# Retention's query and key projected first and turned by DMA, the first norm's root applied at evictions

## The chip, the cores and the metric

The kernel runs on one NeuronCore of a Trainium2 chip. The core has a matrix engine (PE, with its weight loads PEld), a vector engine (DVE), a scalar engine (ACT), a general engine (POOL), and a queue engine (SP), which here issues the loads of weights. All of them run side by side and meet at semaphores. The metric is the device time of one execution in microseconds, and less is better.

## The reference

One decoder layer on 256 tokens of 1024 channels, in float32. Only the first third matters for the change:

```python
h = rms_norm(x, attn_norm)                    # x * rsqrt(mean(x*x) + eps) * gain, one root per token
q_r, k_r, v_r, g_r, q_m, k_m, v_m = split(h @ w_in)
qr = rotary(heads(q_r, 4), pos)               # x1*cos - x2*sin, x1*sin + x2*cos; halves of 64 of 128 channels
kr = rotary(heads(k_r, 4), pos) * 128 ** -0.5
o_r = retention_chunkwise(qr, kr, heads(v_r, 4))          # (qr kr^T * decay) v, 4 heads
o_r = head_group_norm(o_r) * silu(g_r)
o_m = moba_attention(rms_norm(q_m), rms_norm(k_m), v_m)   # here plain causal softmax, 8 heads of 128
gates = sigmoid(h @ w_gate + b_gate)
x = x + (gate_ret * (o_r @ w_ret_o) + gate_moba * (o_m @ w_moba_o)) @ w_out
```

A second norm, an up-projection with a causal convolution of width 3, a gated SiLU and a down-projection follow.

## The kernel before, in words

Weights come as 1 MB halves, numbered n in the order of use: `weights[n]` is 128 x 2048 float32, two halves make one block of 512 output columns. Block b has the halves 2b and 2b+1. Each matrix product is made of three fp32r products: a high part (a rounded copy, made by ACT, L892 or in quarters L898) and a low part (what is left, a subtraction by DVE, L1181 or L1187) of the weights, times a high and a low part of the activations: high by high, high by low, low by high. There are four slots for raw halves and four for split pairs. SP loads half n when the low part of half n-4 is made (L404); ACT makes the high part of half n when half n-4 is used up; DVE makes the low part; PE waits for it (`lo_ready`). "Split n" below is the pair of these two.

Blocks have two forms. In token form (`token_block`, L577 to L579) 128 tokens of activations are stationary and 512 weight columns move: 48 matmuls of 128x512 a block, and the result has tokens on partitions. In channel form (`channel_block`, L638 to L640) 128 weight columns are stationary and the 256 tokens move: 96 matmuls of 128x256, and the result has channels on partitions.

The blocks run in this order before: V_R0 and V_R1 together, their quarters interleaved while x and the weights arrive (`value_products`, L582); Q_R and K_R in channel form; G_R0; the retention scores (L688); G_R1; the retention products (L695); Q_M0 to V_M1 of the attention; then gates and output projections, GATE_R0, RET_O0, GATE_M0, GATE_R1, RET_O1, MOBA_O0, GATE_M1, MOBA_O1; the output block, the up blocks in a loop, the down blocks.

The first norm's root is one number per token (`inv_x`, by POOL). The first four blocks multiply x times gain without the root. For the values it is applied where ACT and DVE read the PSUM banks (L931, L1277). For the rotation PE lays the roots out as a row (`inv_rows`, L671), DVE multiplies the cosine and sine tables by it (L1201); and DVE makes the normalised activations for all later blocks (`normalise`, L1208), which ACT and DVE split into `h_hi` and `h_lo` (L946, L1218). DVE rotates in channel form, where the halves of a head lie on other partitions (`rotate`, L1247 to L1249, and the sums, L1256).

Each engine's program is written out by hand. DVE and ACT go through the blocks in order: `first[b]`, split 2b+4, `second[b]`, split 2b+5, then some blocks' extra work. On ACT, `first[GATE_R0]` is the second group's exponentials (`exps(1)`, L1006), and split 28 follows it.

An array with tokens on partitions is turned into channels on partitions in three steps: POOL copies its 32-bit words into two planes of 16 bits (L483), SP issues DMA transposes of the planes (L369), and DVE or ACT joins the planes again (L1332, `join_words`). SP issues these between the loads, at fixed places: GATE_TURNS, for the retention gates G_R0 and G_R1, stand behind loads 16 and 18.

Of the kernel before, what the change touches and what calls it, by code (L numbers as in the profile page):

```python
# [42 lines left out]
for _name, _count in (("inv_row", 1), ("ret_scores", 4), ("ret_out", 4), ("scores0", 4), ("scores1", 4),  # L43
                      ("moba_out0", 2), ("moba_out1", 2), ("merged_t1", 1), ("norm_sums", 1)):
    UNITS[_name] = (sum(c for _, c in UNITS.values()), _count)
# [12 lines left out]
def hybrid_layer(nc, x, x_chan0, x_chan1, x_chan2, x_chan3, weights, gate_bias_in, cols, ident_in, mask_in, rotary_in, decay_in, out):  # L58
# [9 lines left out]
    with ExitStack() as ctx:  # L68
# [41 lines left out]
        cos_t = area[:, 0:256]  # L110
        sin_t = area[:, 256:512]
        rotary = area[:, 0:512]
        decay = area[:, 512:2048]
        ret_t = area[:, 0:2048].rearrange("p (k s) -> p k s", k=KT)
        qr_t = area[:, 2048:3072].rearrange("p (h s) -> p h s", h=RET_HEADS)
        kr_t = area[:, 3072:4096].rearrange("p (h s) -> p h s", h=RET_HEADS)
# [12 lines left out]
        xg_hi, xg_lo = a_hi[:, 0:KT, :], a_lo[:, 0:KT, :]  # L129
# [7 lines left out]
        hn_t = area[:, 2048:4096].rearrange("p (k s) -> p k s", k=KT)  # L137
# [51 lines left out]
        hn_ready = sem("hn_ready")  # L189
# [17 lines left out]
        h_hi_ready = sem("h_hi_ready")  # L207
        h_ready = sem("h_ready")
        rot_ready = sem("rot_ready")
        v_hi_ready = sem("v_hi_ready")  # L210
# [83 lines left out]
        def value_bank(b, t):  # L294

            return (bank[6 + t] if b == V_R0 else block_bank(b, t))[:, :]
# [12 lines left out]
        def _(sp):  # L309
# [56 lines left out]
            def turn_gates(q):  # L366
                for t in range(NT):
# [31 lines left out]
            GATE_TURNS = {2 * G_R0 + 8: 0, 2 * G_R1 + 8: 1}  # L399
# [48 lines left out]
        def _(pool):  # L448
# [28 lines left out]
            for t in range(NT):  # L477
                pool.wait_ge(sums_x[t], 1)
                inv_sqrt(inv_x[:, t:t + 1], ss_x[:, t:t + 1], 1.0 / D, 1).then_inc(inv_x_ready, 1)
            for q in range(2):  # L480
# [76 lines left out]
        def _(pe):  # L557
            mm = nc.tensor.matmul

            def wait_bank_free(b):  # L560
                if b > Q_R:
# [20 lines left out]
            def value_products(k):  # L582

                for b in (V_R0, V_R1):
                    n, kk = 2 * (k // 4) + b, k % 4
                    hi, lo = (w[:, 512 * kk:512 * kk + 512] for w in w_parts(n))
                    if b == V_R0:
                        pe.wait_ge(xg_hi_ready, k + 1)
                    pe.wait_ge(piece_hi, 2 * k + b + 1)
                    for t in range(NT):  # L590
                        mm(value_bank(b, t), xg_hi[:, k, P * t:P * t + P], hi, start=(k == 0), stop=False)  # L591
                    if b == V_R0:
                        pe.wait_ge(xg_lo_ready, k + 1)
                    for t in range(NT):
                        mm(value_bank(b, t), xg_lo[:, k, P * t:P * t + P], hi, start=False, stop=False)  # L595
# [4 lines left out]
                    for t in range(NT):  # L600
                        ins = mm(value_bank(b, t), xg_hi[:, k, P * t:P * t + P], lo, start=False, stop=(k == KT - 1))
# [3 lines left out]
            def token_block(b, s=(h_hi, h_lo), between=None):  # L605
                for h in range(2):
                    n = 2 * b + h
                    pe.wait_ge(lo_ready, n + 1)
                    if b == G_R0:
                        pe.wait_ge(h_ready, h + 1)  # L610
# [34 lines left out]
            def channel_block(b, r_hi, r_lo):  # L645
                for h in range(2):
                    n = 2 * b + h
                    pe.wait_ge(lo_ready, n + 1)
                    if h == 0:
                        wait_bank_free(b)  # L650
                    channel_half([block_bank(b, 0), block_bank(b, 1)], n, n % SLOTS, r_hi, r_lo, h)\
                        .then_inc(half_used, 1)

            def transposes(name, j, pieces):
                o = start_unit(name, j)
# [15 lines left out]
            def inv_rows():  # L671

                pe.wait_ge(ident_loaded, 16)
                pe.wait_ge(inv_x_ready, NT)
# [992 lines left out]
```

## Time and profile before

| | |
|---|---|
| Median of 3 runs | 450.97 us (449.1 to 451.45) |
| Profiled execution | 449.58 us, its span 447.8 us |
| PE / DVE / ACT / POOL busy | 443.7 / 349.0 / 297.2 / 116.4 us |
| DMA | 101.03 MB, 226 GB/s on average |
| Granted TensorE clock | 1.000 over the span |

Busy time of PE counts a matmul from its start to its modelled end, and consecutive matmuls overlap; what one costs in a row of many is the distance from start to start, which the timeline shows.

### The profile page before, as it was taken

The page shows a single profiled execution, that of the slowest core. Times are in us where ns is not written, and L with a number is a line of the kernel's source. Part 1 is how long each engine was busy: PE and PEld are TensorE (multiplying, and loading weights), DVE is VectorE, ACT ScalarE, POOL GpSimd, SP SyncE. Part 2 cuts the span into 40 slices and gives each one's busy share as a digit, 9 for nine tenths or more (in the row PEclk, how much of TensorE's full clock was granted, in tenths as well). Part 3 has the DMA queues.
Part 4 walks back from the last instruction along what each step waited for, and adds up shares of the span by engine and source line. Part 5 has one row for each costly group of instructions (what it writes and reads, how often), then busy time and mean ns, then how long its engine had stood idle before and what let it go on. Part 6 is the DMA issues. An engine that isn't in the chain of part 4 may idle for free.

```text
span 447.8 us, 5770 instructions
## 1 busy us (share of the span) xinstructions
PE 443.7 (99%) x2189; PEld 376.1 (84%) x2189; DVE 349.0 (78%) x409; ACT 297.2 (66%) x388; POOL 116.4 (26%) x76
## 2 busy tenths in 40 slices
PE   8999999999999999999999999999999999999997
PEld 6899988888888888788888998888888888888886
DVE  5789994876689959985596674789999999996623
ACT  6784453155996857374346557699999999967440
POOL 0100011499470024020120012633333333630000
DMA  8997648557999584976468644898888788854702
GB/s 279 422 417 267 239 187 236 136 177 206 250 287 288 220 201 146 293 248 275 189 215 230 244 181 164 246 219 247 237 237 244 239 250 238 250 157 181 187 1 94
DMA packets 69256, 101.03 MB, mean 226 GB/s; under 512 B 55536, under 2 KB 56432, under 8 KB 59888
## 3 DMA queue, kind: packets, MB, share of 16 engines
q1 hardware_dynamic: 68912, 99.67, 72.2%
q0 software_dynamic: 320, 1.05, 0.7%
q8 instruction: 14, 0.23, 0.2%
q14 instruction: 10, 0.08, 0.1%
HBM read 86.29 MB, written 1.05 MB: 195 GB/s over the span
## 4 chain that ended last, share of the span: by engine, by line
PE 98%; DMA 1%; ACT 0%; issue 0%; DVE 0%; SPq 0%
PE bank L577 12%; PE bank L578 12%; PE bank L579 12%; PE bank L830 8%; PE bank L828 8%; PE bank L829 8%; PE bank L872 4%; PE bank L875 4%; PE bank L873 4%; PE bank L640 3%; PE bank L638 3%; PE bank L639 3%; PE bank L591 2%; PE bank L595 2%; PE bank L624 2%; PE bank L626 2%
## 5 line engine op out<-in xcount | busy, mean ns | idle before, releaser
L1181 DVE TENSOR_TENSOR w_pair<-w_raw,w_pair 128x2048 fp32r<-128x2048 f32 x73 | 176.6, 2438 | 35.0 <-ACT w_pair L892 34.6
L892 ACT ACTIVATE w_pair<-w_raw 128x2048 fp32r<-128x2048 f32 x73 | 139.0, 1921 | 38.9 <-PE bank L579 16.2
L577 PE MATMUL bank<-w_pair,h_hi 128*128 128x512 f32 x192 | 75.2, 392 | 0.0
L578 PE MATMUL bank<-w_pair,h_hi 128*128 128x512 f32 x192 | 74.7, 389 | 0.0
L579 PE MATMUL bank<-w_pair,h_lo 128*128 128x512 f32 x192 | 74.7, 389 | 0.0
L828 PE MATMUL bank<-w_pair,h_hi 128*128 128x512 f32 x160 | 62.2, 389 | 0.0
L829 PE MATMUL bank<-w_pair,h_hi 128*128 128x512 f32 x160 | 62.2, 389 | 0.0
L830 PE MATMUL bank<-w_pair,h_lo 128*128 128x512 f32 x160 | 62.2, 389 | 0.0
L1547 DVE SCALAR_TENSOR_TENSOR area<-area,col 128x256 f32<-128x256 f32 x88 | 47.0, 585 | 3.7 <-ACT area L1123 2.8
L577 PEld LDWEIGHTS bank<-w_pair,h_hi 128*128 128x128 f32 x192 | 36.1, 188 | 7.8 <-DVE w_pair L1181 0.4
L579 PEld LDWEIGHTS bank<-w_pair,h_lo 128*128 128x128 f32 x192 | 36.0, 188 | 7.6
L578 PEld LDWEIGHTS bank<-w_pair,h_hi 128*128 128x128 f32 x192 | 36.0, 188 | 7.2
L638 PE MATMUL bank<-a_hi,w_pair 128*128 128x256 f32 x128 | 35.8, 280 | 0.0
L639 PE MATMUL bank<-a_lo,w_pair 128*128 128x256 f32 x128 | 35.7, 279 | 0.0
L640 PE MATMUL bank<-a_hi,w_pair 128*128 128x256 f32 x128 | 35.7, 279 | 0.0
L829 PEld LDWEIGHTS bank<-w_pair,h_hi 128*128 128x128 f32 x160 | 30.0, 188 | 6.3
L830 PEld LDWEIGHTS bank<-w_pair,h_lo 128*128 128x128 f32 x160 | 30.0, 188 | 6.3
L828 PEld LDWEIGHTS bank<-w_pair,h_hi 128*128 128x128 f32 x160 | 30.0, 188 | 6.1
L544 POOL COPY ys<-ys 128x1024 uint16<-128x1024 uint16 x12 | 24.6, 2046 | 38.1 <-ACT ys L1058 38.1
L872 PE MATMUL bank<-w_pair,a_hi 128*128 128x512 f32 x80 | 31.1, 389 | 0.0
L873 PE MATMUL bank<-w_pair,a_hi 128*128 128x512 f32 x80 | 31.1, 389 | 0.0
L544 POOL COPY area<-ys 128x1024 uint16<-128x1024 uint16 x10 | 21.5, 2148 | 30.2 <-ACT ys L1058 30.2
(186 smaller groups left out, 793.5 us busy)
## 6 DMA issues: line engine op xcount, KB each, us to landing
w_raw<-weights_dram SPq DMA_DIRECT2D x73, 1024.0 KB, 5.7
w_raw<-weights_dram SPq DMA_DIRECT2D x8, 256.0 KB, 4.5
w_raw<-weights_dram SPq DMA_DIRECT2D x4, 512.0 KB, 8.5
ys<-x_dram SPq DMA_DIRECT2D x2, 512.0 KB, 8.5
area<-decay_dram SPq DMA_DIRECT2D x1, 768.0 KB, 9.1
out_dram<-ys SPq DMA_DIRECT2D x3, 256.0 KB, 2.0
xs<-x_chan_dram SPq DMA_DIRECT2D x1, 512.0 KB, 6.1
xs<-gate_bias_dram SPq DMA_DIRECT2D x2, 256.0 KB, 5.7
```

Source lines behind the costliest of these rows:

```text
L577: mm(o, s_hi, hi[:, kk, :], start=(first and kk == 0), stop=False)
L578: mm(o, s_hi, lo[:, kk, :], start=False, stop=False)
L579: ins = mm(o, s_lo, hi[:, kk, :], start=False, stop=(last and kk == 3))
L638: mm(o, s_hi, r_hi[:, k, :], start=(k == 0 and m % 2 == 0), stop=False)
L639: mm(o, s_hi, r_lo[:, k, :], start=False, stop=False)
L640: ins = mm(o, s_lo, r_hi[:, k, :], start=False, stop=(k == KT - 1 and m % 2 == 1))
L828: mm(o, s_hi, hi[:, kk, :], start=(k == 0), stop=False)
L829: mm(o, s_hi, lo[:, kk, :], start=False, stop=False)
L830: ins = mm(o, s_lo, hi[:, kk, :], start=False, stop=(k == KT - 1))
L872: mm(bank[4 + 2 * t + c][:, :], s_hi, hi[:, kk, c, :], start=(k == 0), stop=False)
L892: A(w_parts(n, r)[0], raw[r][:, :], ACT.Copy).then_inc(hi_ready, 1)
L1181: tt(lo, raw[r][:, :], hi.bitcast(f32), ALU.subtract).then_inc(lo_ready, 1)
```

## The change

The order of blocks becomes Q_R and K_R first, interleaved as the values were; then V_R0, V_R1, in token form like all later blocks up to the output block; the rest stays. Query and key are rotated by DVE in token form, with the root as the scalar operand, then split into planes by POOL, turned by four DMA transposes on SP behind loads 10 and 11, and joined by ACT (`rot_join`). K comes first in all three steps.

All blocks before the output multiply x times gain without the root (`h_hi` and `h_lo` hold it from the start); the root is applied at each eviction, as ACT's scale or as the scalar of a `scalar_tensor_tensor`, where a copy or a `tensor_tensor` of the same size stood. `inv_rows`, `scale_tables`, `normalise`, `h_high` and `h_low` go.

The gate turns of G_R0 stand behind load 17 and wait for the retention scores (their target is now the keys' place), those of G_R1 wait for the split retention scores. On ACT `exps(1)` moves behind split 28's high part.

```diff
-(V_R0, V_R1, Q_R, K_R, G_R0, G_R1, Q_M0, Q_M1, K_M0, K_M1, V_M0, V_M1,
+(Q_R, K_R, V_R0, V_R1, G_R0, G_R1, Q_M0, Q_M1, K_M0, K_M1, V_M0, V_M1,
-CHANNEL_BLOCKS = (Q_R, K_R, OUT0, OUT1)
+CHANNEL_BLOCKS = (OUT0, OUT1)
...
-        xg_hi, xg_lo = a_hi[:, 0:KT, :], a_lo[:, 0:KT, :]
+        xg_hi, xg_lo = h_hi, h_lo
...
             def turn_gates(q):
+                if q == 0:
+                    sp.wait_ge(unit_made, unit("ret_scores", RET_HEADS - 1) + 1)
+                else:
+                    sp.wait_ge(ret_p_split, RET_HEADS)
...
-            GATE_TURNS = {2 * G_R0 + 8: 0, 2 * G_R1 + 8: 1}
+            def turn_rotated(q):
+                for t in range(NT):
+                    sp.wait_ge(rot_planes_ready, 2 * q + t + 1)
+                    sp.dma_start(rot_turned[q][t].rearrange("p (b s) -> p b s", s=P), rot_planes[q][t], transpose=True)\
+                        .then_inc(rot_was_turned[q][t], 16)
+
+            ROT_TURNS = {2 * V_R0 + 6: 0, 2 * V_R0 + 7: 1}
+            GATE_TURNS = {2 * G_R0 + 9: 0, 2 * G_R1 + 8: 1}
...
+                if n in ROT_TURNS:
+                    turn_rotated(ROT_TURNS[n])
...
             for q in range(2):
                 for t in range(NT):
+                    pool.wait_ge(rot_ready, 2 * q + t + 1)
+                    nc.gpsimd.tensor_copy(rot_planes[q][t].rearrange("p (w c) -> p w c", w=2),
+                                          rot_tok[q][:, t].bitcast(u16).rearrange("p (c w) -> p w c", w=2))\
+                        .then_inc(rot_planes_ready, 1)
...
             for k in range(KT):
-                value_products(k)
-                if k == 6:
-                    inv_rows()
-            channel_block(Q_R, xg_hi, xg_lo)
-            channel_block(K_R, xg_hi, xg_lo)
+                first_products(k)
+            token_block(V_R0)
+            token_block(V_R1)
             token_block(G_R0)
...
+            def rot_join(q):
+                act.wait_ge(rot_planes_ready, 2 * q + NT)
+                for t in range(NT):
+                    act.wait_ge(rot_was_turned[q][t], 16)
+                    join_words((kr_t, qr_t)[q][:, :, P * t:P * t + P],
+                               rot_turned[q][t].rearrange("p (w h s) -> p w h s", w=2, s=P)).then_inc(rot_joined, 1)
...
-                    A(gate_tok[b - G_R0][:, t], block_bank(b, t)[:, :], ACT.Silu).then_inc(bank_read[b % 2], 1)
+                    A(gate_tok[b - G_R0][:, t], block_bank(b, t)[:, :], ACT.Silu, scale=inv_x[:, t:t + 1]).then_inc(bank_read[b % 2], 1)
...
-                GATE_R0: lambda: sigmoid_gates(GATE_R0), GATE_M0: lambda: sigmoid_gates(GATE_M0),
+                GATE_R0: lambda: (exps(1), sigmoid_gates(GATE_R0)), GATE_M0: lambda: sigmoid_gates(GATE_M0),
...
+                if b in (V_R0, V_R1):
+                    rot_join(b - V_R0)
...
             def rotate(b):
...
+                q, half = (K_R, Q_R).index(b), RET_QK // 2
+                dve.wait_ge(half_used, b + 3)
+                dve.wait_ge(inv_x_ready, NT)
+                dve.wait_ge(rotary_loaded, 16)
...
+                    stt(out=dst, in0=ps, scalar=inv, in1=spread(cos_row[:, t]), op0=ALU.mult, op1=ALU.mult)
+                    stt(out=sine[:, :, 0:half], in0=ps[:, :, half:RET_QK], scalar=inv, in1=spread(sin_row[:, t, 0:half]),
+                        op0=ALU.mult, op1=ALU.mult)
+                    stt(out=sine[:, :, half:RET_QK], in0=ps[:, :, 0:half], scalar=inv,
+                        in1=spread(sin_row[:, t, half:RET_QK]), op0=ALU.mult, op1=ALU.mult).then_inc(bank_read[b % 2], 1)
+                    wait_bank_read(dve, b, t)
+                    tt(dst, dst, sine, ALU.add).then_inc(rot_ready, 1)
...
-                    tt(qn[:, q % 2, t].rearrange("p (h d) -> p h d", h=4),
...
+                    stt(out=qn[:, q % 2, t].rearrange("p (h d) -> p h d", h=4),
...
-                V_R1: lambda: (ret_values_low(V_R0), ret_values_low(V_R1)),
-                Q_R: lambda: rotate(Q_R), K_R: lambda: (rotate(K_R), rotate_sums(K_R)),
+                K_R: lambda: rotate(K_R), V_R0: lambda: (rotate(Q_R), ret_values_low(V_R0)),
+                V_R1: lambda: ret_values_low(V_R1), G_R0: decays, G_R1: group_stats,
...
-                V_R0: lambda: (scale_tables(), normalise()), V_R1: h_low,
```

On DVE, from split 4 on, the program before stands so (`a_lo<-bank` are the low parts of the values, `area<-xs` the normalised activations, `h_lo` their low parts, L1247 to L1249 the start of the query's rotation):

```order
L1181 TENSOR_TENSOR w_pair<-w_raw,w_pair 128x2048
L1201 TENSOR_TENSOR area<-area,bank 128x256 x2
L1208 SCALAR_TENSOR_TENSOR area<-xs,bank 128x256 x8
L1181 TENSOR_TENSOR w_pair<-w_raw,w_pair 128x2048
L1277 SCALAR_TENSOR_TENSOR a_lo<-bank,inv_x,a_hi 128x512 x4
L1181 TENSOR_TENSOR w_pair<-w_raw,w_pair 128x2048
L1218 TENSOR_TENSOR h_lo<-area,h_hi 128x1024 x2
L1181 TENSOR_TENSOR w_pair<-w_raw,w_pair 128x2048
L1247 TENSOR_TENSOR area<-bank,area 128x512
L1248 TENSOR_TENSOR ys<-bank,area 64x512
```

The same place on DVE in the changed program (L1180 is the split, L1217 to L1223 one token tile's rotation, which comes twice for the key, then twice for the query):

```order
L1180 TENSOR_TENSOR w_pair<-w_raw,w_pair 128x2048 x2
L1217 SCALAR_TENSOR_TENSOR ys<-bank,inv_x,area 128x512
L1218 SCALAR_TENSOR_TENSOR area<-bank,inv_x,area 128x4x64
L1220 SCALAR_TENSOR_TENSOR area<-bank,inv_x,area 128x4x64
L1223 TENSOR_TENSOR ys<-ys,area 128x512
...
L1180 TENSOR_TENSOR w_pair<-w_raw,w_pair 128x2048 x2
...
L1243 SCALAR_TENSOR_TENSOR a_lo<-bank,inv_x,a_hi 128x512 x2
L1180 TENSOR_TENSOR w_pair<-w_raw,w_pair 128x2048 x2
```

The splits 4 and 5 now stand together ahead of the key's rotation, 6 and 7 between the key's and the query's, and 8 and 9 behind the query's rotation and the first values.

On SP, the loads of weights (L405 before) and the transposes, from load 8 on, before:

```order
L405 DMA w_raw<-weights_dram 128x2048 x9
L369 DMA_TRANSPOSE area<-area 128x8x128 x2
L405 DMA w_raw<-weights_dram 128x2048 x2
L369 DMA_TRANSPOSE xs<-area 128x8x128 x2
```

and in the changed program (L418 are the loads, L408 the rotated arrays, L375 the gates):

```order
L418 DMA w_raw<-weights_dram 128x2048 x3
L408 DMA_TRANSPOSE ys<-xs 128x8x128 x2
L418 DMA w_raw<-weights_dram 128x2048
L408 DMA_TRANSPOSE ys<-xs 128x8x128 x2
L418 DMA w_raw<-weights_dram 128x2048 x6
L375 DMA_TRANSPOSE area<-area 128x8x128 x2
```

Two pairs of transposes have come in around load 11, and the first gates' pair has moved behind one more load.

On ACT, from the last of the first group's exponentials (L1006, of `xs`) on, before (`w_pair` is a high part of weights, `ys` the second group):

```order
L1006 ACTIVATE xs,row_sum<-xs,neg_max 128x256
L892 ACTIVATE w_pair<-w_raw 128x2048
L1006 ACTIVATE ys,row_sum<-ys,neg_max 128x128
...
L892 ACTIVATE w_pair<-w_raw 128x2048
L977 ACT_TABLE_LOAD
```

and changed:

```order
L1004 ACTIVATE xs,row_sum<-xs,neg_max 128x256
L891 ACTIVATE w_pair<-w_raw 128x2048 x2
L1004 ACTIVATE ys,row_sum<-ys,neg_max 128x128
...
L975 ACT_TABLE_LOAD
```

The high part of split 28 has moved from behind the second group's exponentials to ahead of them.

## Rows read from the trace of the kernel before

**Rows 1.** The page: engines' busy time, chain of waits, two matmul groups.
```profile
PE 443.7 (99%) x2189; PEld 376.1 (84%) x2189; DVE 349.0 (78%) x409; ACT 297.2 (66%) x388; POOL 116.4 (26%) x76
...
PE 98%; DMA 1%; ACT 0%; issue 0%; DVE 0%; SPq 0%
...
L577 PE MATMUL bank<-w_pair,h_hi 128*128 128x512 f32 x192 | 75.2, 392 | 0.0
...
L638 PE MATMUL bank<-a_hi,w_pair 128*128 128x256 f32 x128 | 35.8, 280 | 0.0
```

**Rows 2.** Timeline, PE: start us, length us, engine, line, operation; three block starts.
```profile
27.86 0.28 PE L638 MATMUL bank<-a_hi,w_pair 128*128 128x256 f32 x1
...
50.26 0.40 PE L577 MATMUL bank<-w_pair,h_hi 128*128 128x512 f32 x1
...
61.17 0.60 PE L688 MATMUL bank<-area 128*128 128x256 f32 x2
```

**Rows 3.** Timeline, PE, around the root's row (L677, between these two).
```profile
24.20 0.61 PE L601 MATMUL bank<-w_pair,a_hi 128*128 128x512 f32 x2
...
25.02 0.71 PE L591 MATMUL bank<-w_pair,a_hi 128*128 128x512 f32 x2
```

**Rows 4.** Timeline, DVE and ACT, 24 to 43 us: splits, values, rotation.
```profile
24.18 2.29 DVE L1181 TENSOR_TENSOR w_pair<-w_raw,w_pair 128x2048 fp32r<-128x2048 f32 x1 [1.60 <-ACT w_pair L892]
25.39 1.92 ACT L892 ACTIVATE w_pair<-w_raw 128x2048 fp32r<-128x2048 f32 x1 [1.23 <-DMA w_raw<-weights_dram]
27.17 3.22 DVE L1208 SCALAR_TENSOR_TENSOR area<-xs,bank 128x256 f32<-128x256 f32 x8
30.32 2.28 DVE L1181 TENSOR_TENSOR w_pair<-w_raw,w_pair 128x2048 fp32r<-128x2048 f32 x1
32.52 2.72 DVE L1277 SCALAR_TENSOR_TENSOR a_lo<-bank,inv_x,a_hi 128x512 fp32r<-128x512 f32 x4
41.95 0.68 DVE L1247 TENSOR_TENSOR area<-bank,area 128x512 f32<-128x512 f32 x1
```

**Rows 5.** Turning by the load queue: SP and POOL timelines, issues, the join's instructions.
```profile
67.15 5.14 SPq L369 DMA_TRANSPOSE area<-area  x2
...
area<-area SPq DMA_TRANSPOSE x24, 5.8
...
62.03 2.02 POOL L483 COPY area<-area 128x1024 uint16<-128x1024 uint16 x2 [42.38 <-ACT area L962]
173.33 3.47 POOL L515 COPY area<-ys 128x1536 uint16<-128x1536 uint16 x1 [0.66 <-DVE ys L1372]
...
L1113 ACT ACTIVATE area<-area x22: 1349/1378/1400, 289.8 to 402.7; 128x1024 uint16<-128x1024 uint16 x22
```

**Rows 6.** Timeline, ACT, DVE and PE, around the second exponentials, 162 to 189 us.
```profile
162.21 0.40 ACT L1006 ACTIVATE ys<-ys,neg_max 128x128 f32<-128x128 f32 x1 [6.64 <-DVE neg_max L1363]
165.74 1.90 ACT L892 ACTIVATE w_pair<-w_raw 128x2048 fp32r<-128x2048 f32 x1
167.68 2.29 DVE L1181 TENSOR_TENSOR w_pair<-w_raw,w_pair 128x2048 fp32r<-128x2048 f32 x1 [5.50 <-ACT w_pair L892]
173.19 2.28 DVE L1181 TENSOR_TENSOR w_pair<-w_raw,w_pair 128x2048 fp32r<-128x2048 f32 x1
180.04 4.49 DVE L1181 TENSOR_TENSOR w_pair<-w_raw,w_pair 128x2048 fp32r<-128x2048 f32 x2
182.00 0.39 PE L579 MATMUL bank<-w_pair,h_lo 128*128 128x512 f32 x1
182.39 0.50 PE L577 MATMUL bank<-w_pair,h_hi 128*128 128x512 f32 x1
187.05 1.22 DVE L1394 TENSOR_TENSOR a_lo<-area,a_hi 128x1024 fp32r<-128x1024 f32 x1
187.73 0.39 PE L579 MATMUL bank<-w_pair,h_lo 128*128 128x512 f32 x1
188.37 0.36 PE L695 MATMUL bank<-a_hi 128*128 128x256 f32 x1 [0.25 <-issue]
```

More of the change, by code:

```diff
@@ L292, in block_bank, with first_bank @@
             return bank[2 * (b % 2) + j]
-        def value_bank(b, t):
-            return (bank[6 + t] if b == V_R0 else block_bank(b, t))[:, :]
+        def first_bank(b, t):
+            return (bank[6 + t] if b == Q_R else block_bank(b, t))[:, :]
         def w_parts(n, r=None):
@@ L560, in wait_bank_free @@
             def wait_bank_free(b):
-                if b > Q_R:
+                if b > V_R0:
                     wait_bank_read(pe, b - 2, 1)
@@ L580, in token_half, with first_products @@
                 return ins
-            def value_products(k):
-                for b in (V_R0, V_R1):
+            def first_products(k):
+                for b in (Q_R, K_R):
                     n, kk = 2 * (k // 4) + b, k % 4
                     hi, lo = (w[:, 512 * kk:512 * kk + 512] for w in w_parts(n))
-                    if b == V_R0:
+                    if b == Q_R:
                         pe.wait_ge(xg_hi_ready, k + 1)
@@ L906, in _ @@
                     xg_high(k)
-                    for b in (V_R0, V_R1):
+                    for b in (Q_R, K_R):
                         split_quarter(2 * (k // 4) + b, k % 4)
@@ L1224, in _ @@
                     xg_low(k)
-                    for b in (V_R0, V_R1):
-                        if (k, b) == (4, V_R1):
+                    for b in (Q_R, K_R):
+                        if (k, b) == (4, K_R):
                             dve.wait_ge(warm_done, 1)
                         split_quarter(2 * (k // 4) + b, k % 4)
-            def rotated(b):
-                return (qr_t if b == Q_R else kr_t)
-            def sine_parts(j):
-                return ys[:, 512 * j:512 * j + 512].rearrange("p (h s) -> p h s", h=2)
@@ L1251, in rotate_sums @@
-            def rotate_sums(b):
-                for j in range(2):
-                    wait_bank_read(dve, b, j)
-                    dst = rotated(b)[:, 2 * j:2 * j + 2, :]
-                    tt(dst, dst, sine_parts(j), ALU.add).then_inc(rot_ready, 1)
-                dve.wait_ge(rot_ready, 2 * (b - Q_R) + 2)
+                q, half = (K_R, Q_R).index(b), RET_QK // 2
+                dve.wait_ge(half_used, b + 3)
+                dve.wait_ge(inv_x_ready, NT)
+                dve.wait_ge(rotary_loaded, 16)
@@ new lines, in spread @@
+                def spread(row):
+                    return row.unsqueeze(1).broadcast_to([P, RET_HEADS, row.shape[1]])
+                for t in range(NT):
+                    ps, dst, sine = (part.rearrange("p (h d) -> p h d", h=RET_HEADS)
+                                     for part in (first_bank(b, t), rot_tok[q][:, t], rot_sine[q][:, t]))
+                    inv = inv_x[:, t:t + 1]
+                    stt(out=dst, in0=ps, scalar=inv, in1=spread(cos_row[:, t]), op0=ALU.mult, op1=ALU.mult)
[5 more added lines that the diff above has]
+                    tt(dst, dst, sine, ALU.add).then_inc(rot_ready, 1)
```

151 lines of the change are left out of this document (50 added, 101 removed).

## Prediction

> **What bounds the kernel now.** I read the page first. PE is busy 443.7 of 447.8 us and carries 98% of the chain that ended last [rows 1]; every other engine has idle time that costs nothing. So only two things can move the end: the time that PE needs for its row of matmuls, and the moments at which PE has to wait. The page's mean lengths must not be used for the first: 392 ns and 280 ns [rows 1] are lengths of matmuls that overlap. I went to PE's timeline and took distances from start to start. The two channel blocks Q_R and K_R begin at 27.86 and end where G_R0 begins, at 50.26 [rows 2]: 192 matmuls of 256 columns in 22.40 us, 0.117 each. G_R0, a token block, runs to the scores at 61.17 [rows 2]: 48 matmuls of 512 columns in 10.91 us, 0.227 each. For the second I looked at the two places late in the attention part where a matmul starts later than that [rows 6]. For what could make new waits I read DVE's and ACT's timelines behind the first blocks [rows 4] and the steps of an array turned by DMA [rows 5].
>
> **The change part by part.**
>
> *Form of the first four blocks.* The interleaved first pair keeps its 96 matmuls of 512 columns, now for query and key. The other pair changes from 192 matmuls in 22.40 us to 96 at 0.227, 21.82 us. Gain 0.58.
>
> *The root's row.* Two matmuls that start at 24.20 take 0.45 at this pace, so the next pair was due at 24.65; the row of roots pushed it to 25.02, and that pair took 0.71 in place of 0.61 [rows 3]. Gain 0.37 + 0.10 = 0.47, and V_R0 can start at 27.86 - 0.47 = 27.39, V_R1 at 38.30, G_R0 at 49.21, the scores at 60.12.
>
> The Trainium skill (TensorE: Matmul & The Clock Gate, Back-to-back issue gap) gives 81 ns per matmul at 128 columns and 131 ns at 512 in a stream. By it, with an estimate of 98 ns at 256 columns, two blocks would drop from 18.8 to 12.6 us, a gain of 6.2. This trace does not agree: it shows 227 ns at 512.
>
> *Work of DVE.* Its row ahead of G_R0 loses the tables' scaling, the eight instructions of 3.22 us that made normalised activations, their low parts, and the old rotation; it gets a rotation by token tile. Prices: 512 columns out of PSUM with a scalar 2.72 / 4 = 0.68, 256 columns 3.22 / 8 = 0.40, the sum 0.68 as a plain product of 512 [rows 4]. A tile is 0.68 + 2 x 0.40 + 0.68 = 2.16, an array of two tiles with waits ahead of the sums 4.5. The 256-wide reads are strided and no row shows that form; they cost from 0.40 to 0.68 (the wider row), which makes an array 4.5 to 5.6. I take 4.5, by the row of their size. Chain: low part 4 ends at 26.47; high part 5 ends at 27.31, low part 5 at 29.6 (PE wants it at 32.8); key rotated 34.1; low part 6 at 36.4 (wanted 38.30), low part 7 at 38.7 (wanted 43.8), plus 1.0 for a POOL copy in between (below), 39.7; query rotated 44.2; low values of V_R0, 2 x 0.68, 45.6; low part 8 at 47.9, wanted 49.21; low part 9 at 50.2, wanted 54.7. So nothing is late; the thinnest lead is 1.3 us, at G_R0. V_R0's low values also free its bank before. With the upper price this lead becomes a wait of 0.9.
>
> *Copies of POOL.* Four new ones, 1.0 us each where nothing is in their way [rows 5] (the first POOL row). The copy at 173.33 is half as long again, 1.5 by that pace, but took 3.47: it started as DVE's split of 173.19 to 175.47 ran, and got through after it [rows 5, 6]. So a copy can lie behind a split and then delay the next one by its own length. I count one such delay (the key's second tile, between splits 6 and 7), since the other three fall beside instructions that read PSUM; bounds are 0 and four, 4 us. The Trainium skill (SBUF — State Buffer, SBUF: two separate sides) says the same more sharply and speaks against this change: a POOL instruction and a DVE instruction with two SBUF inputs hold the pair of ports in turn, and the other is wholly blocked. The row agrees.
>
> *Turning on SP.* Load 10 follows low part 6, at 36.4; the key's second planes are there at 37.4; two transposes hold SP 5.14 us [rows 5], to 41.9. Load 11 waits behind them from 38.7 to 41.9, and is wanted by ACT only after V_R1, at 52: hidden. The query's planes come at about 45.3; its second transpose is issued by then, ends on SP at about 49, and lands, at 5.8 from the issue [rows 5], near 51. Load 12 goes at 49 in place of 47.9 and is wanted after 61: hidden. ACT cannot reach the query's join before V_R1's values and splits 10 and 11: 49.21 + 2 x 0.6 + 2 x 1.92 = 54.2, then two joins of 1.38 [rows 5], 57.0. PE wants them at 60.12: lead 3.1. The key's join at 44 to 47 waits on ACT with V_R1's values queued behind it, which are due at 49.21.
>
> *The root at evictions.* Scaled activations and three-operand instructions stand in for unscaled ones of the same size, 0.68 both ways on DVE [rows 4]: nothing. From -0.1 to +0.1 an eviction, with PE ahead by whole microseconds.
>
> *Split 28 ahead of the exponentials.* Before, DVE stood idle 5.50 us until the high part of 165.74 was made, since ACT did the exponentials from 162.21 first [rows 6]. Now low part 28 runs during the exponentials, and what follows on DVE starts when these end, near 165.8 in place of 169.97: some 3 to 4 us earlier from there on. Two waits of PE end with that row. Low part 30 ends at 182.33 (180.04 plus half of 4.49), and PE's matmul came 0.39 behind the last instead of 0.227, with 0.11 more on its own length: 0.27. The attention output waits for DVE's instruction that ends at 188.27: 188.37 - 187.73 - 0.227 = 0.41 [rows 6]. Both drop; next due there are the turned pairs' joins, which by the same shift end some 2 us ahead of PE. Gain 0.68; at least 0, if DMA landings hold the chain instead.
>
> Sum: 0.58 + 0.47 + 0.68 = 1.73. The profiled execution took 449.58, so 447.85. The median of three runs is 1.39 above that execution; on it the forecast is 449.2, 0.4% below. A difference of 0.5% (2.25 us) is about what a measurement of this kernel can tell from none.
>
> **Rivals.**
>
> 1. *The narrow blocks cost what the page's lengths say*: 192 x 0.280 = 53.8 against 96 x 0.392 = 37.6, a gain of 16.2 in place of 0.58, 434 us. For it are the page's means; against it are the start-to-start distances, which leave no room. 2%. By the figures of the Trainium skill's page on TensorE, named above, the time would be 443.6.
>
> 2. *The late waits stay*, because a pair turned by DMA and not the split ends them: gain 1.05, 449.9. For it: DVE's last instruction ahead of 188.37 depends on such pairs. Against: these are issued 3 us earlier too. 15%.
>
> 3. *The other executions hold more waits than the profiled one.* Three runs spread over 2.35 us. Leads of about 1.3 us, as low part 29's, which ends at 175.47 for a matmul half of a block (5.45) ahead of 182.23, become waits when a load lands late. Then a DVE that is 3 us earlier there gives back up to 1 us more: 448.2 or less, beyond 0.5% when over 0.5 us of the spread goes. 25%.
>
> 4. *DVE is late for G_R0*: one mechanism, four copies of POOL between DVE's two-input instructions in its fullest stretch. With all four in the way (3 us beyond the one counted) and the strided reads at the upper price (2 x 1.1), low part 8 ends at 53.1 and PE waits 3.9 us at G_R0: 453.1. It decides from 1.3 us of lateness; it makes the kernel slower than before from 3.0, and slower by 0.5% from 5.3. For it is the row of 3.47; against it, that most of the rotation reads PSUM. 12%, half of it near no change, and to it I add what I overlook in the new transposes.
>
> **How the numbers follow.** Forecast 46%, rivals 2%, 15%, 25%, 12%. The likeliest case alone spans 448.6 to 449.9. The range is 447.2 to 452.0: down to rival 3 with most of the spread gone, up to rival 4 with a wait of about 2.8. Faster by over 0.5%: 27% (rivals 1 and 3). Slower by over 0.5%: 8%. Within: 65%.
>
> **What would show it.** In the profile of the changed kernel: G_R0's first matmul near 49.2 and the scores near 60.1; no idle time of PE between 27 and 60; low part 8 ended about 1 us before G_R0; the query's joins ended before 60; the waits at 182 and 188 gone; and the rest of PE's row as long as before. A gap ahead of V_R1 or G_R0 would speak for rival 4, one ahead of the scores for a late turn. The forecast is wrong if the channel blocks' replacement shifts G_R0 by several microseconds either way, or if PE waits anywhere behind 190 where it did not before.

## The result, and the profile after

The changed kernel took 447.43 us (median of five runs, 447.05 to 447.54), the kernel before 449.72 in the same comparison (449.10 to 451.45). The ratio is 0.9943, 95% interval 0.9922 to 0.9964: 0.57% faster. The time lies inside the range; the sign forecast as likeliest, no measurable change, was wrong. The interval still holds the 0.4% of the forecast's sum, so this comparison alone doesn't show that the sum was too small; the second experiment does. The profiled execution took 447.43 with a span of 445.6 us, where the one before took 449.58 with 447.8: 2.15 less.

The page after, to hold beside [rows 1]: engines' busy time and the chain of waits.

```profile
PE 441.4 (99%) x2089; PEld 370.7 (83%) x2089; DVE 341.5 (77%) x397; ACT 304.0 (68%) x390; POOL 118.2 (27%) x80
...
PE 93%; DMA 4%; SPq 1%; DVE 1%; ACT 1%; issue 0%
```

PE lost 100 matmuls and 2.3 us of busy time; it still bounds the kernel. The chain now has 4% of DMA in it: it runs back past V_R0 into the load of split 4, as the next rows show.

PE's timeline after (columns as in [rows 2]): the end of the first pair of blocks, V_R0's start, the scores, and the start of the attention output.

```profile
26.26 0.61 PE L622 MATMUL bank<-w_pair,h_hi 128*128 128x512 f32 x2
26.99 0.50 PE L598 MATMUL bank<-w_pair,h_hi 128*128 128x512 f32 x1
...
59.77 0.60 PE L689 MATMUL bank<-area 128*128 128x256 f32 x2
...
186.03 0.39 PE L600 MATMUL bank<-w_pair,h_lo 128*128 128x512 f32 x1
186.26 0.28 PE L696 MATMUL bank<-a_hi 128*128 128x256 f32 x1
```

V_R0 was forecast at 27.39 and the scores at 60.12; both came some 0.4 us earlier, since the first products ran at full pace sooner in this execution (below). Two matmuls from 26.26 take 0.45, so V_R0 was due at 26.71 and waited 0.28, plus 0.11 on its own length, for low part 4. From 26.99 to 59.77 are 32.78 us for 144 matmuls, 0.228 each: no wait. The attention output follows its predecessor by 0.23, where it had waited 0.41 [rows 6].

DVE's timeline after, 24 to 50 us, against [rows 4]: low part 4, the key's first tile, low parts 6 and 7, low parts 8 and 9 (x2: two in a row).

```profile
24.64 2.29 DVE L1180 TENSOR_TENSOR w_pair<-w_raw,w_pair 128x2048 fp32r<-128x2048 f32 x1 [1.61 <-ACT w_pair L891]
...
29.98 0.74 DVE L1217 SCALAR_TENSOR_TENSOR ys<-bank,inv_x,area 128x512 f32<-128x512 f32 x1
30.64 0.47 DVE L1218 SCALAR_TENSOR_TENSOR area<-bank,inv_x,area 128x256 f32<-128x256 f32 x1
31.04 0.47 DVE L1220 SCALAR_TENSOR_TENSOR area<-bank,inv_x,area 128x256 f32<-128x256 f32 x1
31.54 0.69 DVE L1223 TENSOR_TENSOR ys<-ys,area 128x512 f32<-128x512 f32 x1
...
34.32 5.33 DVE L1180 TENSOR_TENSOR w_pair<-w_raw,w_pair 128x2048 fp32r<-128x2048 f32 x2
...
45.23 4.48 DVE L1180 TENSOR_TENSOR w_pair<-w_raw,w_pair 128x2048 fp32r<-128x2048 f32 x2
```

The strided reads of 256 columns took 0.47 and followed each other by 0.40 and 0.50: an array came to 4.34, where 4.5 was taken. Splits 6 and 7 took 5.33 where 8 and 9 took 4.48, so one copy of POOL cost 0.85, where 1.0 was counted. Low part 8 ended at 45.23 + 2.24 = 47.47, forecast 47.9.

The turning after, against [rows 5]: POOL's copy of the key's second tile, SP's two pairs of transposes, ACT's joins of key and query.

```profile
34.47 3.04 POOL L498 COPY xs<-ys 128x1024 uint16<-128x1024 uint16 x1 [1.13 <-DVE ys L1223]
37.01 7.84 SPq L408 DMA_TRANSPOSE ys<-xs  x2
45.51 5.77 SPq L408 DMA_TRANSPOSE ys<-xs  x2
46.15 2.60 ACT L939 ACTIVATE area<-ys 128x1024 uint16<-128x1024 uint16 x2 [3.08 <-DMA ys<-xs]
53.85 2.59 ACT L939 ACTIVATE area<-ys 128x1024 uint16<-128x1024 uint16 x2
```

The transposes held SP 7.84 and 5.77 us, not 5.14, and ACT waited 3.08 for the key's. None of it reached PE: the key's joins ended at 48.75, forecast 47, and ACT's next work was due 0.33 us later; the query's ended at 56.44, forecast 57.0, wanted at 59.77.

ACT and DVE after, around the second exponentials, against [rows 6].

```profile
162.09 2.28 DVE L1180 TENSOR_TENSOR w_pair<-w_raw,w_pair 128x2048 fp32r<-128x2048 f32 x1
162.21 0.40 ACT L1004 ACTIVATE ys<-ys,neg_max 128x128 f32<-128x128 f32 x1 [5.19 <-DVE neg_max L1330]
176.24 4.50 DVE L1180 TENSOR_TENSOR w_pair<-w_raw,w_pair 128x2048 fp32r<-128x2048 f32 x2
184.22 1.21 DVE L1362 TENSOR_TENSOR a_lo<-area,a_hi 128x1024 fp32r<-128x1024 f32 x1
```

Low part 28 now runs beside the exponentials. Low parts 30 and 31 start at 176.24, not 180.04; the last instruction ahead of the attention output ends at 185.43, not 188.27. PE waits nowhere in between. The lead at the output is 0.83 us, not the 2 of the forecast: DVE now waits 1.42 us at 182.15 for turned pairs to land.

So the sum of the two profiled executions came out: 2.15 us of span against 1.73 forecast, and 0.4 of it is the earlier start of V_R0. What failed is how it was carried to the other executions.

### The profile page after: what moved, and what is told of

It reads as the page before. It is cut to its first block, busy times and chain, and to the rows that moved or that the text cites. A ratio compares the mean times of both kernels' runs of the same rounds, so it can differ in the third digit from the quotient of the medians.

```text
span 445.6 us, 5569 instructions
## 1 busy us (share of the span) xinstructions
PE 441.4 (99%) x2089; PEld 370.7 (83%) x2089; DVE 341.5 (77%) x397; ACT 304.0 (68%) x390; POOL 118.2 (27%) x80
## 3 DMA queue, kind: packets, MB, share of 16 engines
q0 software_dynamic: 320, 1.05, 0.7%
HBM read 86.29 MB, written 1.05 MB: 196 GB/s over the span
## 4 chain that ended last, share of the span: by engine, by line
PE 93%; DMA 4%; SPq 1%; DVE 1%; ACT 1%; issue 0%
PE bank L598 14%; PE bank L599 14%; PE bank L600 14%; PE bank L828 8%; PE bank L827 8%; PE bank L829 8%; PE bank L872 4%; PE bank L871 4%; PE bank L874 4%; DMA w_raw<-weights_dram 4%; PE bank L657 2%; PE bank L659 2%; PE bank L658 2%; PE bank L643 2%; PE bank L645 2%; PE bank L644 2%
## 5 line engine op out<-in xcount | busy, mean ns | idle before, releaser
L1180 DVE TENSOR_TENSOR w_pair<-w_raw,w_pair 128x2048 fp32r<-128x2048 f32 x73 | 176.9, 2443 | 37.5 <-ACT w_pair L891 37.3
L598 PE MATMUL bank<-w_pair,h_hi 128*128 128x512 f32 x224 | 87.7, 391 | 0.1
L600 PE MATMUL bank<-w_pair,h_lo 128*128 128x512 f32 x224 | 87.2, 389 | 0.0
L599 PE MATMUL bank<-w_pair,h_hi 128*128 128x512 f32 x224 | 87.2, 389 | 0.0
L829 PE MATMUL bank<-w_pair,h_lo 128*128 128x512 f32 x160 | 62.2, 389 | 0.0
L828 PE MATMUL bank<-w_pair,h_hi 128*128 128x512 f32 x160 | 62.2, 389 | 0.0
L827 PE MATMUL bank<-w_pair,h_hi 128*128 128x512 f32 x160 | 62.2, 389 | 0.0
L598 PEld LDWEIGHTS bank<-w_pair,h_hi 128*128 128x128 f32 x224 | 42.1, 188 | 9.2 <-DVE w_pair L1180 0.5
L600 PEld LDWEIGHTS bank<-w_pair,h_lo 128*128 128x128 f32 x224 | 42.0, 188 | 8.9
L599 PEld LDWEIGHTS bank<-w_pair,h_hi 128*128 128x128 f32 x224 | 42.1, 188 | 8.4
L827 PEld LDWEIGHTS bank<-w_pair,h_hi 128*128 128x128 f32 x160 | 30.0, 188 | 6.3
L829 PEld LDWEIGHTS bank<-w_pair,h_lo 128*128 128x128 f32 x160 | 30.0, 188 | 6.3
L828 PEld LDWEIGHTS bank<-w_pair,h_hi 128*128 128x128 f32 x160 | 30.0, 188 | 6.1
L1112 ACT ACTIVATE area<-area 128x1024 uint16<-128x1024 uint16 x22 | 28.7, 1376 | 0.0
L874 PE MATMUL bank<-w_pair,a_lo 128*128 128x512 f32 x80 | 24.6, 389 | 0.0
L967 ACT ACTIVATE a_hi<-bank,inv_x 128x128 fp32r<-128x128 f32 x32 | 11.3, 387 | 19.1 <-PE bank L600 19.1
```

The source lines that it names most:

```text
L598: mm(o, s_hi, hi[:, kk, :], start=(first and kk == 0), stop=False)
L599: mm(o, s_hi, lo[:, kk, :], start=False, stop=False)
L600: ins = mm(o, s_lo, hi[:, kk, :], start=False, stop=(last and kk == 3))
L827: mm(o, s_hi, hi[:, kk, :], start=(k == 0), stop=False)
L828: mm(o, s_hi, lo[:, kk, :], start=False, stop=False)
L829: ins = mm(o, s_lo, hi[:, kk, :], start=False, stop=(k == KT - 1))
```

## The experiments

Two theories stood against each other. A lead is the time by which a part is ready before PE wants it. *Lead theory*: most executions of the kernel before hold more late waits than the profiled one, split 28's move removes them all, and that is the gain beyond the sum. *Rival*: the form and the root's row are worth more than their rows said.

**The kernel before, unchanged.**

> The kernel before, unchanged, a second time, with a profile of its own. Theory A (executions of before differ because PE waits at thin leads between 165 and 195 us and in the head): times spread over 1.5 us or more again, and where this profile is longer than 447.8 us of span, the excess lies in PE's waits behind 170 us. Theory B (the spread lies outside the span, in the launch): the spans agree within 0.5 us and the times do not. Theory C (the head): PE's first product and the end of the first interleaved pair move by 0.5 us or more from execution to execution, because of landings.

Measured: 450.43 us (449.40 to 451.73, 12 runs), ratio 1.0002 (0.9986 to 1.0018). This profiled execution took 451.21, 1.63 more than the first. First the first one's DVE and POOL, where DVE makes the negated row maxima of the second group's scores (`neg_max`), which the exponentials wait for:

```profile
161.64 0.54 DVE L1363 TENSOR_SCALAR neg_max<-row_max 128x8 f32<-128x8 f32 x1
...
160.68 2.88 POOL L515 COPY area<-xs 128x1536 uint16<-128x1536 uint16 x2 [26.82 <-PE bank L720]
```

Then the same place in this one, and what PE met behind it (in brackets the idle time and what ended it):

```profile
160.66 2.88 POOL L515 COPY area<-xs 128x1536 uint16<-128x1536 uint16 x2 [26.34 <-PE bank L720]
162.08 1.48 DVE L1363 TENSOR_SCALAR neg_max<-row_max 128x8 f32<-128x8 f32 x1
169.06 2.29 DVE L1181 TENSOR_TENSOR w_pair<-w_raw,w_pair 128x2048 fp32r<-128x2048 f32 x1 [5.50 <-ACT w_pair L892]
...
182.25 0.39 PE L579 MATMUL bank<-w_pair,h_lo 128*128 128x512 f32 x1
183.77 0.50 PE L577 MATMUL bank<-w_pair,h_hi 128*128 128x512 f32 x1 [1.13 <-DVE w_pair L1181]
...
189.12 0.39 PE L579 MATMUL bank<-w_pair,h_lo 128*128 128x512 f32 x1
189.98 0.36 PE L695 MATMUL bank<-a_hi 128*128 128x256 f32 x1 [0.47 <-issue]
```

The negated maxima, 8 columns, came 0.44 us later than in the first execution. There they had ended with POOL's first copy, at 162.18; here they fell behind the second and ended at 163.56. So 0.44 of lateness became 1.38 on low part 28, and PE waited 1.40 at 182 and 0.63 at 189, with 0.20 at 171 in all 2.23 us, against 0.68 before. The 1.55 more of waits are nearly all of the 1.61 more of span. The 0.44 began with a landing: at 118 ACT waited 0.88 us for an array turned by DMA, 0.36 in the first execution, and DVE's row hung on it.

The Trainium skill (SBUF — State Buffer, SBUF: two separate sides) tells of a port pair that POOL and some of DVE's instructions lock against each other for a whole instruction. The prediction weighed it for the new copies alone; these rows agree with it at a copy that had been there all along.

**Split 28's move alone**, on the kernel before.

```diff
 # ACT, first:
-GATE_R0: lambda: exps(1), GATE_R1: ...
+GATE_R1: ...
 # ACT, second:
-GATE_R0: lambda: sigmoid_gates(GATE_R0), ...
+GATE_R0: lambda: (exps(1), sigmoid_gates(GATE_R0)), ...
```

> The kernel before with one thing changed: split 28's high part ahead of the second exponentials. The forecast's term: 0.68 us less than the profiled execution of before, 448.9, with the waits at 182 and 188 us gone and all else as it was. Theory A: over 1 us less than the median of before in this comparison, and the spread of its times falls below 0.7 us, since the thin leads were what differed. Theories B and C: the spread stays as before's.

Measured: 448.71 us (448.38 to 449.17, 11 runs), ratio 0.9971 (0.9959 to 0.9983): 1.30 (0.77 to 1.85) of the 450.01 that the kernel before took in this comparison, not 0.68. Its own PE rows at the attention output:

```profile
187.33 0.39 PE L579 MATMUL bank<-w_pair,h_lo 128*128 128x512 f32 x1
187.55 0.28 PE L695 MATMUL bank<-a_hi 128*128 128x256 f32 x1
```

No wait is left between 165 and 190, and the runs spread over 0.8 us where 31 of the kernel before spread over 3.4. In this comparison the move takes away the spread, not only the waits of one execution.

**Everything but that move**, the changed kernel with the exponentials ahead of split 28 (the diff above, backwards).

> The changed kernel with that one part undone: the second exponentials ahead of split 28's high part again. The forecast's term: 0.68 us over the changed kernel, 448.1, waits of 0.27 and 0.41 back near 180 and 186 us. Theory A: 1 us or more over it, with a spread of over 1 us. Theories B and C: 0.7 over it, spread as the changed kernel's (0.5).

Measured: 449.38 us (448.58 to 451.03, 12 runs), ratio 0.9989 (0.9976 to 1.0001). PE and DVE in it:

```profile
159.15 0.58 PE L598 MATMUL bank<-w_pair,a_hi 128*128 128x512 f32 x1
...
167.97 2.29 DVE L1180 TENSOR_TENSOR w_pair<-w_raw,w_pair 128x2048 fp32r<-128x2048 f32 x1 [5.50 <-ACT w_pair L891]
180.33 4.49 DVE L1180 TENSOR_TENSOR w_pair<-w_raw,w_pair 128x2048 fp32r<-128x2048 f32 x2
...
181.17 0.39 PE L600 MATMUL bank<-w_pair,h_lo 128*128 128x512 f32 x1
182.68 0.50 PE L598 MATMUL bank<-w_pair,h_hi 128*128 128x512 f32 x1 [1.12 <-DVE w_pair L1180]
```

PE is 1.12 us ahead of the profiled execution before, at the scores (60.05 against 61.17) and still at 159.15 (160.27). But DVE's row is not: low parts 30 and 31 start at 180.33, against 180.04. So PE waits 1.28 + 0.11 at 182 where it had waited 0.27, and the attention output starts at 188.42, against 188.37. In this execution the gain of the first blocks is gone by then; over the runs 450.01 - 449.38 = 0.63 of 1.05 is left, and the interval, from none to 1.08, holds none and all of it.

DVE's row is not late by chance here. Its maxima start 2.51 to 2.56 us behind PE's matmul of 159.15 in all nine profiles with the new blocks, this one among them; in the four with the old blocks it is 1.38 (the first profile), 1.83, 2.33 and 2.48. The rows point at the root at the evictions. In the attention's query and key blocks ACT squares the heads, eight instructions of 128x128 a block, ahead of the next high parts; before:

```profile
100.99 0.28 ACT L970 ACTIVATE a_hi<-bank 128x128 fp32r<-128x128 f32 x1 [5.09 <-PE bank L579]
...
103.00 3.78 ACT L892 ACTIVATE w_pair<-w_raw 128x2048 fp32r<-128x2048 f32 x2
```

and here, with the root as scale:

```profile
99.86 0.37 ACT L967 ACTIVATE a_hi<-bank,inv_x 128x128 fp32r<-128x128 f32 x1 [4.37 <-PE bank L600]
...
102.62 3.77 ACT L891 ACTIVATE w_pair<-w_raw 128x2048 fp32r<-128x2048 f32 x2
```

The eight take 2.76 us in place of 2.01, 0.34 each in place of 0.25. PE releases them 1.13 us earlier than before, and the high parts behind them, which DVE's splits wait for, start 0.38 earlier. No run changes the evictions alone, so this is read from rows and not shown by an experiment. By these rows PE's early gain is lost to the evictions, unless split 28's move hides them. Whether the times themselves add up, 1.30 and 0.63 against the 2.29 of the medians in the first comparison, the intervals don't tell. From this kernel to the changed one the ratio goes from 0.9989 to 0.9943, 2.1 us of 450 across two comparisons, and the profiled execution by 2.23.

**The root's row put back**, between the first products, in the changed kernel.

```diff
+                if k == 6:
+                    pe.wait_ge(ident_loaded, 16)
+                    pe.wait_ge(inv_x_ready, NT)
+                    for t in range(NT):
+                        mm(bank[4][:, P * t:P * t + P], inv_x[:, t:t + 1].broadcast_to([P, P]), ident[:, :],
+                           start=(t == 0), stop=(t == NT - 1))
```

> The changed kernel with the two matmuls that lay the roots out as a row put back behind the seventh pair of tiles, into a bank that nobody reads. The forecast's term: 0.47 us later from there to the end, 447.9. Rival: the changed kernel's PE waits about 0.4 us for split 4 right behind the first pair, and the two matmuls fill just this wait, so the end moves by 0.1 or less and the row's removal gave nothing by itself.

Measured: 448.22 us (447.52 to 448.51, seven runs), ratio 0.9959 (0.9942 to 0.9976). Its PE rows, to hold beside [rows 3]:

```profile
24.69 0.61 PE L747 MATMUL bank<-ident,inv_x 128*128 128x128 f32 x4
25.05 0.71 PE L612 MATMUL bank<-w_pair,h_hi 128*128 128x512 f32 x2
...
27.89 0.39 PE L598 MATMUL bank<-w_pair,h_hi 128*128 128x512 f32 x1
```

V_R0 starts 0.49 later than in the kernel of the last experiment (27.40), whose first products began the same way: the term of 0.47 holds there. In the profile after, where V_R0 waited for low part 4, most of it would have been hidden: with the row the first pair would have ended at 26.71 + 0.47 = 27.18, against a start of 26.99 that was 0.11 longer.

**The changed kernel again.**

> The changed kernel, unchanged, so that the others of this comparison stand beside it. 447.4, spread about 0.5 us. If the thin leads between 165 and 195 us were what made the executions of before differ, its profile has no wait of PE there.

Measured: 447.79 us (447.40 to 449.69, six runs), ratio 0.9935 (0.9910 to 0.9961), no wait between 165 and 190. Five of the six lie between 447.40 and 447.92; the result repeats.

**POOL's pair copies kept away from the maxima**, on the kernel before: are they what makes DVE late there?

```diff
             pool.wait_ge(unit_made, unit("scores1", 3) + 1)
+            pool.wait_ge(neg_max_ready, 2)
```

> The kernel before with one wait added: POOL's copies of the first group's probabilities begin only when DVE has made the second group's negated maxima. Theory D (these copies hold the pair of SBUF ports, DVE's small instruction for the maxima waits for whichever copy is under way, 0.54 us in one profile and 1.48 in the other, and the exponentials, split 28 and PE's waits behind move with it): the instruction takes 0.25 or less, the exponentials start by 161.9, PE waits at most 0.3 in all between 165 and 190, the times have a spread under 1 us around 449.2, that is 0.8 to 1.2 below the median of before. Rival: the instruction waits for something else (the last row maximum), stays over 0.5, and the spread of before stays.

Measured: 449.65 us (448.72 to 451.68, 12 runs), ratio 0.9969 (0.9949 to 0.9989). DVE, POOL and PE in it:

```profile
143.08 1.38 DVE L1325 COPY area<-xs 128x1024 uint16<-128x1024 uint16 x2 [0.36 <-DMA xs<-area]
...
162.30 0.17 DVE L1364 TENSOR_SCALAR neg_max<-row_max 128x8 f32<-128x8 f32 x1
162.59 2.88 POOL L516 COPY area<-xs 128x1536 uint16<-128x1536 uint16 x2 [28.50 <-DVE neg_max L1364]
...
182.69 0.50 PE L578 MATMUL bank<-w_pair,h_hi 128*128 128x512 f32 x1 [0.60 <-DVE w_pair L1182]
```

Without the copies beside them the maxima take 0.17; in the other twelve profiles they end 0.02 to 0.03 us behind the end of one of the copies. So the lock is shown: 0.37 us in one execution, 1.31 in the other. But DVE came to them 0.22 later still than in the second profile of the kernel before, after it had waited 0.36 for a transfer to land at 143, and PE waited 1.48 in all. The median fell by 1.37, but the spread stayed, at 3.0 us. The lock is one cause of the lateness, late landings are another; how often each acts is open.

**Low part 8 made twice, and three times**, in the changed kernel.

```diff
+                if isinstance(n, int) and n == 8:
+                    step(tt(lo, raw[r][:, :], hi.bitcast(f32), ALU.subtract))
                 tt(lo, raw[r][:, :], hi.bitcast(f32), ALU.subtract).then_inc(lo_ready, 1)
```

> The changed kernel with DVE making the low part of split 8 twice, 2.3 us of cover taken away ahead of G_R0. By the chain of the forecast (low part 8 ended 47.5 and was wanted 48.8) PE now waits 0.9 to 1.1 us at G_R0 and the kernel ends that much later, 448.4. Rival (a thin lead is made up elsewhere, or the cover was larger than the trace shows): under 0.3 us. Rival (later steps lose their cover too): 2 us or more.

> The changed kernel with the low part of split 8 made three times, so that it ends some 4.5 us later. Theory (low part 8 leads by 1.3 us, as the order of the changed kernel gave): TensorE waits about 3.2 us at G_R0 and the whole is 450.0 to 450.9, 3.0 less what the later splits give back; made twice it cost 0.8. Rival theory (the lead is much longer than the trace shows, as G_R0's first products read other columns): under 1.5 us, 447.6 to 449.

Measured: twice 448.62 us (447.96 to 450.05, seven runs), ratio 0.9954 (0.9931 to 0.9978), 0.83 above the changed kernel in the same comparison; three times 451.17 (449.90 to 454.67, 12 runs), ratio 1.0035 (1.0015 to 1.0056). The profiled execution with two shows no wait at G_R0: its first products were slow, V_R0 started at 29.30, and it took 449.61. So the 0.83 is a difference of medians without a trace behind it. PE at G_R0, with three:

```profile
49.02 0.39 PE L600 MATMUL bank<-w_pair,h_lo 128*128 128x512 f32 x1
52.05 0.50 PE L598 MATMUL bank<-w_pair,h_hi 128*128 128x512 f32 x1 [2.65 <-DVE w_pair L1183]
```

3.03 in place of 0.227, with 0.11 on its length: 2.91 us of waiting for 4.57 of delay, so the lead was 1.7 in this execution; the span is 2.93 above that of the repeated changed kernel, whose V_R0 starts at the same time. Nothing is given back later. Over the runs it cost more than that; five of the 12 show a mean granted clock of 0.992 to 0.996 and take 451.87 to 454.67, the other seven 449.90 to 451.61.

**Each copy of the rotation twice**, in the changed kernel.

```diff
+                    step(nc.gpsimd.tensor_copy(rot_planes[q][t].rearrange("p (w c) -> p w c", w=2),
+                                               rot_tok[q][:, t].bitcast(u16).rearrange("p (c w) -> p w c", w=2)))
```

> The changed kernel with each of POOL's four copies of the rotation made twice, so that the port that POOL shares with VectorE is held some 2 us longer for each array while VectorE splits. Theory of rival 4 (the copies are what can make G_R0's low part late): low part 8, which ends 1.3 us before TensorE wants it, is pushed by up to 2 times 1.0 us for each array; TensorE then waits 0 to 0.8 us at G_R0, and the time is 447.8 to 448.6. Rival theory (the copies' hold is short and VectorE takes it up in its idle time): no wait of TensorE at G_R0, low part 8 at most 1.2 us later, time as the changed kernel's, 447.4 to 447.8.

Measured: 448.45 us (447.82 to 448.80, six runs), ratio 0.9956 (0.9939 to 0.9972). DVE and PE in it:

```profile
46.60 5.31 DVE L1182 TENSOR_TENSOR w_pair<-w_raw,w_pair 128x2048 fp32r<-128x2048 f32 x2
...
49.03 0.39 PE L602 MATMUL bank<-w_pair,h_lo 128*128 128x512 f32 x1
49.76 0.50 PE L600 MATMUL bank<-w_pair,h_hi 128*128 128x512 f32 x1 [0.34 <-DVE w_pair L1182]
```

Low parts 8 and 9 begin 1.37 later than in the changed kernel (1.16 of it are two of the rotation's sums, 1.27 in place of 0.69 each, beside copies), and one of them loses another 0.83 to a copy; PE waits 0.50 + 0.11 at G_R0, and the span is 0.64 above that of the repeated changed kernel, whose V_R0 starts at the same time. Rival 4's mechanism is real and its place right. It takes twice the copies to reach PE.

**Split 4 in two pieces of 1024 columns**, for the wait at 26.5 of the changed kernel; then the same with nine warm-up matmuls for seven.

```diff
+                if isinstance(n, int) and n == SLOTS:
+                    A(w_parts(n, r)[0][:, 0:1024], raw[r][:, 0:1024], ACT.Copy).then_inc(piece_hi, 1)
+                    A(w_parts(n, r)[0][:, 1024:2048], raw[r][:, 1024:2048], ACT.Copy).then_inc(hi_ready, 1)
+                    return
...
-WARM_UP = 7
+WARM_UP = 9
```

> The changed kernel with split 4 made in two pieces of 1024 columns on ACT and DVE, so that its low part is ready about 0.9 us earlier. In the profile of the changed kernel PE waited 0.27 us for it, and its next matmul was 0.11 longer. If every execution has this wait, 0.4 us less, 447.05. If the head's landings decide (executions whose first products start late run into no wait there), 0 to 0.2 less on the median.

> The changed kernel with split 4 in two pieces of 1024 columns and nine warm-up matmuls in place of seven. Theory (the head: products that start after an idle TensorE begin 427 ns apart in some executions): with two more matmuls ahead the idle time before the first product shrinks, every first product starts 227 ns apart, and the time is 446.9 to 447.4 with a spread under 1 us. Rival theory (the warm-up has nothing to do with it, or two more of them only push the products back): first product at 4.8 to 5.4 us, the same spread of 1 to 3 us, time 447.3 to 447.9.

Measured: in two pieces 447.27 us (446.87 to 449.69, seven runs), ratio 0.9915 (0.9893 to 0.9936), the lowest median of all, 0.5 below the changed kernel in the same comparison (447.79), whose ratio of 0.9935 (0.9910 to 0.9961) overlaps: not settled. Its profiled execution began too slowly to meet the wait (below). With nine warm-up matmuls 447.52 (446.84 to 448.10, six runs), ratio 0.9939 (0.9922 to 0.9956), in another comparison: in its profile the first product starts at 4.98 and V_R0 at 27.10 without a wait, the spread was 1.3 us, and no gain over seven is shown.

## Why the prediction was wrong, point by point

- *Form of the first four blocks, 0.58*: from V_R0 to the scores before and after are 33.31 and 32.78, so 0.53. Right.
- *The root's row, 0.47*: 0.49, put back alone, where V_R0 doesn't wait for low part 4. Right.
- *DVE's row, POOL's copies, the turning*: no new wait behind V_R0; low part 8 within 0.45 us and the query's joins within 0.6 of their forecasts. Right, though the transposes took longer than their rows and the key's joins ended 1.75 late, hidden.
- *V_R0 at 27.39*: right by the sum, but low part 4 was not named as what is late next. In the profile after, where the first products run at full pace from the first, PE waits 0.39 for it.
- *The root at evictions, nothing*: wrong on ACT, by the third experiment's rows. The price was taken from DVE's 512 columns, where two took 1.40 in place of 1.28; ACT's squares of 128 columns take 0.09 more each, inside the 0.1 allowed, but eight stand in a row, 0.75. In the changed kernel PE doesn't wait for it, since split 28 has moved.
- *Split 28 ahead of the exponentials, "Gain 0.68"*: **this term is the step that failed, by its size.** The mechanism is as described, and in the profiled pair it gave 0.78 (PE's lead on the kernel before was 1.41 us at the block that starts at 158.86, and 2.19 at the one behind the attention output, 188.48 against 190.67). But 0.68 was the sum of waits in one quick execution: DVE's maxima were nearer behind PE there (1.38) than in any other profile. Further profiles of kernels with the old order on ACT hold 2.23, 1.48 and 1.75 between 165 and 190; all nine with the new order hold none. Measured, it is 1.30 (0.77 to 1.85) by itself and about 2.1 on top of the other terms.
- *"The median of three runs is 1.39 above that execution; on it the forecast is 449.2"*: the same fault in one sentence. It carried the whole 1.39 over to the changed kernel, as if it were in every kernel. Part of it was the draw of three runs: with two more the median is 449.72. Of the rest, where a longer execution was profiled its excess of 1.63 was late waits, and the change removes those: the changed kernel's median is its profiled execution, 447.43, and the sum on that basis, 447.85, was 0.4 off.
- *Rivals*: 3 was the case. It named the place, and leads of about 1.3 us that become waits in other executions; what made DVE late in the profiles was not a late load but a copy of POOL beside the maxima and turned arrays that landed late. Its price, up to 1 us more, holds for the move alone (0.62 more) and was too low on top of the other terms; 25% was too little, with three runs 2.35 us apart. 1 is out, by the 0.53 above. 2 did not come, since the waits went with the split; the third experiment, which brings them back, leaves 0.63 and tells it neither from 1.05 nor from none. 4 needed twice the copies.

What stays open: how the lateness before splits between POOL's lock and late landings, whether two pieces of split 4 beat the changed kernel, and what the scaled evictions cost by themselves.

## What to carry to other kernels

A wait in one profile is one draw: when the runs spread, look for leads shorter than the spread, and let the range of an edit that widens them reach to what the median lies above the quickest run (1.4 us in the 31 runs, where the edit gave 1.30), not only to the wait in view. Before adding gains on one engine, ask which instructions of another engine the same edit makes longer, and count them in a row; the gain can end there. And when a profiled execution is quicker than the median, ask what the difference is made of before carrying it to the changed kernel.

## What the runs showed of the hardware

The first products are the other source of spread. PE's start in the profiled execution of the kernel with split 4 in two pieces:

```profile
5.42 1.19 PE L612 MATMUL bank<-w_pair,h_hi 128*128 128x512 f32 x2 [1.08 <-ACT w_pair L901]
6.41 1.05 PE L616 MATMUL bank<-w_pair,h_lo 128*128 128x512 f32 x2
```

and of the changed kernel's:

```profile
4.74 0.70 PE L612 MATMUL bank<-w_pair,h_hi 128*128 128x512 f32 x2 [0.55 <-ACT w_pair L897]
5.27 0.63 PE L616 MATMUL bank<-w_pair,h_lo 128*128 128x512 f32 x2
```

In the first, pairs follow each other by 0.85 us, 0.427 a matmul, until 9.8, and V_R0 starts at 29.38, not 26.99; that execution took 449.69. The warm-up matmuls ahead are 0.427 apart as well. The granted clock of the windows reads 1.00 throughout, since that trace holds no record of the clock, but the distance is that of the lower level: 512 columns at 1.2 GHz. The Trainium skill (TensorE: Matmul & The Clock Gate, Wait — 56ns, not 53.3ns?) gives 426.7 ns for it, and the trace agrees. The repeated changed kernel lies between: 0.427 a matmul until 6.6, V_R0 at 27.50. In nine of the 13 traces the record of the granted clock begins, at its full level, somewhere between 3.90 us (the changed kernel) and 6.71, and from there the products follow each other at full pace: 6.62 in the repeated changed kernel. So what differs between executions is the moment at which the clock rises. PE's idle time ahead of the first product, 1.08 us above and 0.55, doesn't decide it: in the second experiment it was 0.76, and the products ran at full pace from the first; in the third it was 0.26, and they ran 0.427 apart until 6.4.

The rotated arrays' DMA transposes, pairs of 128x1024 two-byte words beside 1 MB loads, differed from one profile to the next: a pair held SP between 3.98 and 7.84 us, and landed at a median of 4.0 to 8.4 us from the issue, where [rows 5] have 5.8.
